# First projection's copies in smaller transfers, one PSUM evacuation on ScalarE, and a new order of loads and splits at the start of the second block

**Trace summary.** The page is one execution under the profiler, slowest core; times in us unless marked ns, Lnnn a source line. Parts: engine busy times, 40 slices in busy tenths (PEclk is TensorE's granted clock), DMA queues, the critical chain, the costliest instruction groups (busy, mean ns, idle before and its releaser), DMA issues. The chain is left out here.

```text
span 3103.6 us, 33015 instructions
## 1 busy us (share of the span) xinstructions
PE 2959.3 (95%) x12802; PEld 2157.3 (70%) x12802; DVE 2454.1 (79%) x2701; ACT 869.5 (28%) x1448; POOL 422.4 (14%) x557
## 2 busy tenths in 40 slices
PE   8999999699998999999999999999899999889999
PEld 4444445456776888888888888887666666678887
DVE  7979999998996888999899999998467877762221
ACT  3000000596334331111111121212353644631111
POOL 2211121001342431011000000000011201000000
PEclk9999999899999999999999999999999998999999
DMA  7576553301457547677666666662343643454231
GB/s 216 171 179 165 169 149 82 116 1 58 143 179 253 144 140 201 178 200 198 164 164 157 164 156 169 161 163 54 121 117 99 161 140 74 149 170 132 85 109 41
DMA packets 223267, 441.78 MB, mean 142 GB/s; under 512 B 20512, under 2 KB 133832, under 8 KB 215240
## 3 DMA queue, kind: packets, MB, share of 16 engines
q1 hardware_dynamic: 187176, 324.05, 34.8%
q0 software_dynamic: 34784, 107.24, 14.6%
q10 hardware_dynamic: 1152, 8.39, 0.7%
HBM read 324.01 MB, written 85.98 MB: 132 GB/s over the span
## 5 line engine op out<-in xcount | busy, mean ns | idle before, releaser
L1891 PE MATMUL PS<-HX,WH 128*128 128x512 f32 x1536 | 599.2, 390 | 6.9 <-DVE MB L1773 5.0
L1892 PE MATMUL PS<-HX,WH 128*128 128x512 f32 x1536 | 598.3, 389 | 0.0
L1893 PE MATMUL PS<-HX,WL 128*128 128x512 f32 x1536 | 598.2, 389 | 0.0
L842 PE MATMUL PS<-M 128*128 128x512 f32 x1024 | 443.7, 595 | 9.3 <-DVE M L645 8.1
L842 PEld LDWEIGHTS PS<-M 128*128 128x128 f32 x1024 | 195.0, 191 | 257.8 <-issue 247.8
L1891 PEld LDWEIGHTS PS<-HX,WH 128*128 128x128 f32 x1536 | 288.8, 188 | 67.9 <-DVE MB L1773 5.9
L120 DVE SCALAR_TENSOR_TENSOR HP<-MF,HP 128x1024 f32<-128x1024 f32 x252 | 323.5, 1284 | 15.6 <-DMA MF<-h_scratch 7.5
L1893 PEld LDWEIGHTS PS<-HX,WL 128*128 128x128 f32 x1536 | 288.7, 188 | 60.1
L1892 PEld LDWEIGHTS PS<-HX,WH 128*128 128x128 f32 x1536 | 288.8, 188 | 59.7
L120 DVE SCALAR_TENSOR_TENSOR M<-M 128x1024 f32<-128x1024 f32 x160 | 205.6, 1285 | 26.6 <-DMA M<-c_feat 21.1
L2603 PE MATMUL PS<-WH,YH 128*128 128x512 f32 x512 | 201.9, 394 | 7.4 <-DVE WL L2594 6.9
(11 more groups left out here) (231 smaller groups left out, 5119.4 us busy)
## 6 DMA issues: line engine op xcount, KB each, us to landing
MF<-h_scratch SPq DMA_DIRECT2D x380, 256.0 KB, 5.1
M<-c_feat POOLq DMA_DIRECT2D x186, 256.0 KB, 4.4
MF<-w_in SPq DMA_DIRECT2D x52, 512.0 KB, 4.7
WL<-MF POOLq DMA_DIRECT2D x46, 512.0 KB, 4.5
M<-u_scratch SPq DMA_DIRECT2D x16, 1024.0 KB, 4.8
M<-c_decay POOLq DMA_DIRECT2D x48, 256.0 KB, 3.9
M<-M POOLq DMA_DIRECT2D x45, 256.0 KB, 3.3
M<-x SPq DMA_DIRECT2D x18, 512.0 KB, 4.1
```

The costliest lines, as they stand in the source:

```text
L842: ins = t.matmul(ps[:, c, :], wt[:, k], HT[:, k, TC * c:TC * c + TC], start=(k == 0), stop=(k == KD - 1))
L1891: t.matmul(dst, wh, hh, start=(k == 0), stop=False)
L1892: t.matmul(dst, wh, hl, start=False, stop=False)
L1893: ins = t.matmul(dst, wl, hh, start=False, stop=(k == KD - 1))
```

**Old kernel.**

- median of three runs: 3097.03 us
- profiled execution: 3105.35 us, span 3103.6 us
- TensorE (PE) busy: 2959.3 us, 95%
- VectorE (DVE) busy: 2454.1 us, 79%
- ScalarE (ACT) busy: 869.5 us, 28%
- GpSimd (POOL) busy: 422.4 us, 14%
- DMA moved: 441.78 MB, mean 142 GB/s

**Computes.**

```python
# first block
h = rmsnorm(x, pre_norm_g)
proj = einsum('bsd,de->bse', h, w_in)               # q, k, v, g_a, u_p, g_p: 18 tiles of 128 columns
a = banded_attention(q, k, v, rel_bias, sink) * silu(g_a)
p = multiscale_pool(u_p, pool_w, pool_scale) * silu(g_p)
x = x + rmsnorm(einsum('bse,ed->bsd', concatenate([a, p]), w_out), post_norm_g)
# second block
h = rms_norm(x, pre_norm_w)
proj = h @ w_in_2                                   # 4096 + 3 * 1024 columns; sg_v is 1024 of them
k = hyena_filter(L, ...)                            # a small MLP of sines on position features
vn = normalise(sg_v, per head) * sgu_norm_w + sgu_norm_b
mixed = einsum('hpq,bnqhd->bnphd', sgu_w, vn) + sgu_b
...
x = x + rms_norm(concatenate([y_a, y_b]) @ w_out_2, post_norm_w)
```

**Change tried.**

- The bias table's store (four transfers of two heads, at tiles 5 to 8) and its skewed load (four, at tiles 9 to 12) are cut in pieces; the copy of w_out inside HBM, one transfer at tile 6 before, is eight at tiles 10 to 17.
- In the mixing loop the transposed features of tiles 0 to 13 are evacuated by ScalarE in eight pieces of 128 columns; before, VectorE did each in one operation of 1024. Tile 14 stays on VectorE.
- VectorE takes all four low halves of the values' weights and the low halves of feature tiles 0 to 3 ahead of the evacuation of tile 14.
- SyncE issues the gate's constants behind the store of the values of step 1, and the filter's constants behind that of step 2; before, both groups stood ahead of the first such store.
- The filter operations that fill the loop are counted out a little differently.

```diff
@@ first_sync
-            if j == 8:
+            if 5 <= j < 9:
+                h = slice((j - 5) * REL_HEADS, (j - 4) * REL_HEADS)      # REL_HEADS = H // 4
                 sp.wait_ge(rel_out, 1)
-                sp.dma_start(rel_d[:, :, 0:REL], RELO[0:H, :].unsqueeze(1).to_broadcast([H, P, REL])).then_inc(rel_stored, 16)
-            if j == 10:
-                sp.wait_ge(rel_stored, 16)
-                sp.dma_start(BIAS, bass.AP(rel_d.tensor, P - 1, [[REL, P], [P * (REL + 1), H], [1, W_KEYS]])).then_inc(bias_in, 16)
+                sp.dma_start(rel_d[h, :, 0:REL], RELO[h, :].unsqueeze(1).to_broadcast([REL_HEADS, P, REL])).then_inc(rel_stored, 16)
+            if 9 <= j < 13:
+                h0 = (j - 9) * REL_HEADS
+                if j == 9:
+                    sp.wait_ge(rel_stored, 64)
+                skewed = bass.AP(rel_d.tensor, h0 * P * (REL + 1) + P - 1, [[REL, P], [P * (REL + 1), REL_HEADS], [1, W_KEYS]])
+                sp.dma_start(BIAS[:, h0:h0 + REL_HEADS], skewed).then_inc(bias_in, 16)
...
-            if j == 6:
-                sp.dma_start(wo_d, A["w_out"][0]).then_inc(wo_copied, 16)
+            if j >= n1 - KD:
+                k = j - (n1 - KD)
+                sp.dma_start(wo_d[P * k:P * k + P], A["w_out"][0][P * k:P * k + P]).then_inc(wo_copied, 16)
@@ first_scalar
+        def turned_features(i):
+            if i:
+                s.wait_ge(ht_stored, 16 * i)
+            s.wait_ge(hs_transposed, i + 1)
+            bank = 4 + 2 * (i % 2)
+            for k in range(KD):
+                ins = s.activation(HT2[:, k], PS[:, bank + k // 4, P * (k % 4):P * (k % 4) + P], ACT.Copy, scale=G2[:, k:k + 1])
+            ins.then_inc(h2_done, 1)
...
             if i + 2 < NT:
                 features_high(i + 2)
+            if 0 < i < NT - 1:
+                turned_features(i - 1)
@@ first_vector
             if i == NT - 1:
                 ahead_of_last()
                 features_out(v, i - 1)
-                behind_features()
...
-            if 0 < i < NT - 1:
-                features_out(v, i - 1)
             first_layer_work(3)
             if i + 2 < NT:
                 features_low(i + 2)
-            first_layer_work(4 if i < 7 else 3)
+            first_layer_work(4 if i < 9 else 3 if i < NT - 2 else 1)
@@ values_sync
+                def gate_constants():
+                    sp.wait_ge(low_done, 2)
+                    sp.dma_start(SNBA..., A["sgu_norm_b_2"].partition_broadcast(P)).then_inc(bias_in, 16)
+                    sp.dma_start(SGBA..., A["sgu_b_2"].partition_broadcast(P)).then_inc(bias_in, 16)
+                    for b in range(2):
+                        sp.wait_ge(first.x1_stored[b], 16 * NT // 2)
+                    sp.dma_start(SGTA, A["sgu_w_2"].rearrange("h q p -> q h p")).then_inc(bias_in, 16)
+                def filter_constants():          # ten small loads, before at the end of behind_stores
...
                 for i in (8, 9):
                     tokens(i)
-                ...                              # the gate's constants stood here
...
                     if s >= 1 and s + 9 < NT:
                         tokens(s + 9)
+                    if s == 1:
+                        gate_constants()
+                    if s == 2:
+                        filter_constants()
@@ values_vector
                 def first_split():
                     values_low(0)
                     features_low(0)
                     features_low(1)
-
-                def values_split():
                     values_low(1)
                     values_low(2)
                     features_low(2)
                     values_low(3)
                     features_low(3)
```

More of the change, by code:

```diff
@@ L313, in first_block @@
     NCONST = 9
+    REL_HEADS = H // 4
     def keys_of(n):
@@ L370, in first_sync @@
         sp.dma_start(GA, ga_d.rearrange("g p t -> p g t")).then_inc(ga_in, 16)
-        sp.wait_ge(wo_copied, 16)
+        sp.wait_ge(wo_copied, 16 * KD)
         for k in range(KD):
@@ L575, in features_out, with first_vector @@
         ht_evac(v, i, 4, hs_transposed, G2, HT2, h2_done)
-    def first_vector(v, ahead_of_last, behind_features):
+    def first_vector(v, ahead_of_last):
         chain = [0]
@@ L654, in first_vector @@
         pos[0] = EARLY_OPS
-        v.wait_ge(bias_in, 16)
+        v.wait_ge(bias_in, 64)
         def softmax_in(st):
@@ L1304, in tokens @@
                     sp.dma_start(raw(i).rearrange("p k t -> p (k t)"), h2_d[i]).then_inc(hh_in[i % 4], 16)
+                def gate_constants():
+                    sp.wait_ge(low_done, 2)
+                    sp.dma_start(SNBA.rearrange("p a b -> p (a b)"), A["sgu_norm_b_2"].partition_broadcast(P)).then_inc(bias_in, 16)
+                    sp.dma_start(SGBA.rearrange("p a b -> p (a b)"), A["sgu_b_2"].partition_broadcast(P)).then_inc(bias_in, 16)
+                    for b in range(2):
+                        sp.wait_ge(first.x1_stored[b], 16 * NT // 2)
+                    sp.dma_start(SGTA, A["sgu_w_2"].rearrange("h q p -> q h p")).then_inc(bias_in, 16)
+                def filter_constants():
+                    for half in range(2):
+                        p = slice(HID * half, HID * half + HID)
+                        sp.dma_start(W2[p, 0], A["filt_w2_2"]).then_inc(const_in, 16)
+                        sp.dma_start(W3[p], A["filt_w3_2"]).then_inc(const_in, 16)
+                        sp.dma_start(VEC3[p], A["filt_vec3"]).then_inc(const_in, 16)
+                        sp.dma_start(VEC[p], A["filt_vec"]).then_inc(const_in, 16)
+                    sp.dma_start(NW, A["sgu_norm_w_2"]).then_inc(const_in, 16)
+                    sp.dma_start(CW.rearrange("p a b -> p (a b)"), A["conv"]).then_inc(const_in, 16)
                 def ahead_of_last():
@@ L1318, in behind_stores @@
                         tokens(i)
[L1319 to L1326, removed]
                 first.sync(sp, ahead_of_last, behind_mix, behind_stores)
@@ L1331, in values_sync @@
                     tokens(i)
[L1332 to L1337, removed]
                 a = 0
@@ L1459, in values_split @@
                     features_low(3)
-                first.vector(v, first_split, values_split)
+                first.vector(v, first_split)
                 for s in range(STEPS):
```

**Outcome.** Faster: a run takes 1.2% less time than it did.

The kernel takes 3061.16 us after the change, the median of four runs (3054.88 to 3065.64), against 3097.74 us before. The medians lie 36.6 us apart; the ratio is 0.9876, with a 95% interval of 0.9856 to 0.9896, which makes a gain of 38.4 us on 3097.74, between 32 and 45. The forecast was a gain of 27 us.

A forecast was written before the change was run, and what follows sets the result against it. It took TensorE and VectorE as both nearly full in the first projection and mixing loop, later stages as bound by TensorE; 18 + 4 + 5 = 27 us takes 3097 to 3070 us, range 3060 to 3084.

The forecast's parts named there:

- The rows: First projection: with both transfers in pieces, VectorE's 21.1 us of waits for feature rows go, less 3 us: 18 us gained.
- The mixing loop: Mixing loop: VectorE loses one 1.22 us operation per pass; of TensorE's 5.6 us wait before its transposes, 4 us gained.
- ScalarE's share of it: Mixing loop: ScalarE's eight pieces, estimated at 3.2 us, fit the 3.6 us per pass in which it waits for VectorE.
- The values: Values: new order returns most of ScalarE's 11.0 us store wait and TensorE's 5.4 us; with earlier low halves, 5 us gained.
- That later stages keep the gain: Stages after the values: bound by TensorE, so the summed gain of 27 us stays.
- The way to a slower kernel: Rows run dry behind eight copies; small evacuations hold up squares 1 us in 14 passes: 3111 us; chance of slower 0.03.

**Why the prediction was wrong: one term right, two too small.**

The main cause of the gain is that VectorE no longer runs out of feature rows during the first projection. It lost 21.1 us in four waits for rows before and 2.3 us after, and the mixing loop begins 18.7 us sooner, almost half of the gain; with the bias table stored and loaded whole again, and nothing else put back, the waits were 22.0 us and the kernel took 3080.6 us against 3061.2. The forecast had this term right. It had the mixing loop and the values too small, as it priced only the idle time that it saw on TensorE: in the loop VectorE's work set the length of a pass, and at the values more than one wait went.

- **The rows: 18 us forecast, 18.7 measured.** The forecast put the waits down to one large copy and one large store that fill the DMA engines while four row buffers run dry, and took off 3 us for new waits. The size held, and that both transfers cause the waits. It did not say how the two share the loss, and they overlap: w_out's copy put back whole alone costs 12.0 us of the loop's start, the bias table put back whole alone 19.8 us. Seen from before, the copy in pieces alone wins nothing, as the loop then starts at 733.4 us against 732.3, the bias table in pieces alone 6.7 us, and only both together 18.7. The copy went as 64 packets of 65,536 bytes, some 3 us each; the store, put back whole, as packets of 2,044 bytes that took 270 ns each on average and kept as much as seven DMA engines of 16 busy. So, other than forecast, the store did not fill the DMA engines; rows issued beside it landed late all the same, after 12.4 us against 7.2 beside a piece, and what held them back stays open. It also stays open how much of w_out's part comes from the cut and how much from the later tiles.
- **The store's pieces.** The pieces of two heads keep one to two engines busy at 110 ns a packet on average, so the cut by heads does more than shorten a burst: fewer engines work on it at a time. The Trainium skill, "DMA: Bandwidth & Descriptors", section "Why a DMA increments its semaphore by 16 and not by 1", says that such a transfer is split over the largest number of engines up to 16 that divides the slowest dimension of both sides; by that rule it would be 8 for eight heads and 2 for two. The trace agrees as far as busy time can show it: 36 us of packets in a stretch of 5 us with the whole store, 5 to 9 us with a piece. The same page of the Trainium skill, section "Queues, rings and completion order", says that an engine goes from one queue to the next only between whole packets; VectorE's wait of 8.5 us behind the packets of 65,536 bytes, with w_out copied whole, fits that, but no run here had the same bytes in smaller packets at the same time.
- **The mixing loop: 4 us forecast, 8.4 measured. This is a step that failed.** The forecast took TensorE's idle time before the transposes, 5.6 us, as all that a lighter VectorE could give back. But VectorE set the length of a pass: 12.5 to 13.6 us with seven filter operations, 12.35 with six, and TensorE alone needs 11.8. In a pass of 12.35 us (858.01 to 870.36) VectorE is busy for 12.1 and waits for nobody. With the evacuation back on VectorE the loop took 202.2 us; when one filter operation per pass was put off as well, it took 191.3 us, just as with the evacuation on ScalarE. So the bound was VectorE's sum per pass, not where the evacuation is done. The idle time before the transposes fell by 4.1 us, about what was forecast; what the forecast missed is that the wait was only partly visible as idle time. TensorE's busy time in the loop fell from 193.4 to 189.1 us with the same 882 recorded instructions. The timeline of one pass with six filter operations shows it, before and then after (start, length, engine and line; the last product of a tile, the eight transposes, the first product of the next tile):

```profile
906.92 0.39 PE L897 MATMUL PS<-WOL,FH 128*128 128x512 f32 x1
907.40 1.09 PE L765 MATMUL PS<-M 128*128 128x128 f32 x8
908.49 0.47 PE L895 MATMUL PS<-WOH,FH 128*128 128x512 f32 x1
```

```profile
880.96 0.39 PE L911 MATMUL PS<-WOL,FH 128*128 128x512 f32 x1
881.19 1.03 PE L779 MATMUL PS<-M 128*128 128x128 f32 x8
881.98 0.48 PE L909 MATMUL PS<-WOH,FH 128*128 128x512 f32 x1
```

  From product to product it is 1.57 us before and 1.02 after, 0.55 us more in this pass, of which some 0.1 us is marked idle. In the passes of 13.6 us it is 2.8 to 2.9 us, with 1.35 to 1.4 marked idle. The Trainium skill, "Trainium Kernel Development and Optimization", section "Performance Expectations", warns that matmul busy time is a bad metric for how close a kernel is to roofline, because matmuls are pipelined; here 4.3 of the 8.4 us stood in busy time.
- **ScalarE's share of it.** The forecast allowed an estimated 3.2 us a pass for the eight pieces, in 3.6 us of waiting. They overlap and took 2.2 us, and the loop shows no cost of them: 191.3 us, as long as with the evacuation on VectorE and one filter operation less a pass.
- **The values: 5 us forecast, 12.1 measured. This is the other step that failed.** It counted one wait of 5.4 us for ScalarE, behind a store that stood behind the constants, and next to nothing for the other waits, 6.0, 2.5 and 0.9 us, or for the clock. In all TensorE's idle time in this stage fell from 14.8 to 4.6 us. With the constants' loads put back early alone, the stage grew by 7.2 us, for 4.6 us of waiting: behind this wait the clock granted to TensorE was 0.50 for 6.8 us, its lower level (1.2 GHz of 2.4), and the mean of the stage went from 0.99 to 0.97. With the low halves put back behind the evacuation of tile 14 alone, it grew by 4.3 us, 2.5 of them a wait. The first value's own wait fell from 6.0 to 3.7 us; it stayed at 3.7 in all six runs with a part of the change put back, which kept the new count of filter operations or thinned it, so I put it down to the two operations less in pass 14. That is argued by elimination and not shown, as no run put the count back. The parts, 7.2 + 4.3 + 2.3 us, make 13.8 against 12.1, so they may overlap a little.
- **That later stages keep the gain** held: the second projection took 1084.3 us before and 1084.4 after.
- **The way to a slower kernel**, eight copies that starve the rows and small evacuations that hold up the squares, did not come about: VectorE waited 2.3 us for rows in all, and the loop was 8.4 us shorter.

**What to carry to other kernels.**

Where two engines are both nearly full in a loop, add up each engine's work per pass and compare the sums; the idle time shown on the engine that matters can be less than what the other one costs it (here 4.1 of 8.4 us). A background transfer can starve a stream of loads though the DMA engines are not full on the mean (share 0.61 at 165 to 230 us, with the bias table stored whole): look at how long the loads take to land while it runs, and try it in pieces that are short or keep few engines busy. Losses on one stream of loads need not add up (12.0 and 19.8 us alone, 18.7 together), so undoing one of two causes can win nothing.

**What the runs showed of the hardware that was not expected.**

A store of 2.1 MB from eight partitions took 45 to 51 us, in packets of 2,044 bytes at 240 to 270 ns each on average (about 300 where they were densest), and the same bytes from two partitions at a time went at 110 ns each. The stall of TensorE in the values cost more than itself: 4.6 us of waiting made a stage 7.2 us longer, and behind it the granted clock was at its lower level for 6.8 us. The long convolution, the same work in every run, took 495 to 506 us in the profiled runs at mean granted clocks of 0.95 to 0.98, so two profiled executions of the same code can differ there by 10.8 us, more than the mixing loop gained.
